# A weight stream whose bound on what is under way is counted in bytes instead of transfers

## The chip, the cores and the metric

The kernel runs on the eight cores of one Trainium2 chip. Every core runs the same program on its own 32 of the 256 positions, and every core reads the whole of the weights from HBM; nothing is exchanged between cores. The metric is the device time in microseconds of the slowest core. DMA transfers of weights are issued by the sequencer of SyncE (SP) and run on the core's 16 DMA engines; each transfer is split over all 16, and its semaphore reaches its full count, 16, when all of them have landed their parts.

## The reference

One residual block of a hybrid encoder, all in float32, with 256 positions and a model width of 2048:

```python
h = rmsnorm(x, norm_mix_pre[l])
proj = h @ w_in[l]                       # 2048 x 5136
c_a, c_g, z, xbc, dt_raw = jnp.split(proj, [...], axis=-1)
u = c_a * jax.nn.sigmoid(c_g)
u = causal_depthwise_conv(u, conv_dw_w[l], conv_dw_b[l])      # 31 taps
u = jax.nn.silu(layernorm(u, conv_ln_g[l], conv_ln_b[l]))
xbc = jax.nn.silu(causal_depthwise_conv(xbc, ssd_conv_w[l], ssd_conv_b[l]))  # 4 taps
...
y = ssd_chunked(xh, dt, a_head, bm, cm) + xh * ssd_d[l][:, None]
y = grouped_rmsnorm(y * silu(z)) * ssd_norm_w[l]              # written out in the reference
mix = jnp.concatenate([u, y], axis=-1) @ w_out[l]             # 2048 x 2048
x = x + rmsnorm(mix, norm_mix_post[l])
h = rmsnorm(x, norm_ffn_pre[l])
f = (jax.nn.silu(h @ w_gate[l]) * (h @ w_up[l])) @ w_down[l]  # width 5632
x = x + rmsnorm(f, norm_ffn_post[l])
```

## The kernel before, in words

All weights pass once through `ring`, a buffer in SBUF of `SLOTS` = 8 slots, each `UNIT` = 4096 float32 on each of 128 partitions, which is 2 MB. The list `stream` holds the 101 transfers in the order in which TensorE uses them; I number them from 0:

- 0 to 19: the input projection (`w_blocks`, `w_glu`, `w_c`, `w_z`), 2 MB each;
- 20 to 27: `w_out`, 2 MB each;
- 28 to 59: the first two passes of gate and up (`w_ffn`, 512 columns of each for each quarter of the array), 2 MB each;
- 60 to 75: the third pass, of 384 columns, 1.5 MB each (4096 elements would not divide evenly);
- 76 to 95: `w_down`, 2 MB each;
- 96 to 98: `w_last`, three single chunks of the down projection, 1 MB each;
- 99 and 100: `w_end`, the last chunk in two halves of 512 KB.

SP issues them one after another. Ahead of transfer n it waits for two things. One is that an earlier transfer has landed, which bounds how much is under way at once: before, this is transfer n − 3, whatever the sizes (`FLIGHT` = 3, so at most three transfers are under way). The other is that TensorE is done with transfer n − 8, whose slot n takes (`multiplied`). Each slot has a semaphore `unit_loaded[n % 8]`, so in the listings below the number behind `unit_loaded` is the awaited transfer's number modulo 8.

TensorE waits for each transfer, multiplies it, and increments `multiplied`. VectorE and ScalarE work between the products: convolutions, scan and norms in the input projection's time, SwiGLU between the passes. After the last half of the down projection there is a short serial end: squares on ScalarE (L451), the sum over the quarters on TensorE (L897), root, reciprocal, the residual sum on VectorE (L698), and two stores of 128 KB, one issued by SP (L292) and one by ScalarE.

Nothing but SP's waits decides when a transfer starts. The DMA engines take the parts of successive transfers in the order of issue, each engine by itself, so one engine may be at transfer n while another is still at n − 1; the bound on what is under way is also a bound on how far apart they can get.

Of the kernel before, what the change touches and what calls it, by code (L numbers as in the profile page):

```python
# [53 lines left out]

UNIT = 4096
SLOTS = 8
FLIGHT = 3
GLU_K = UNIT // (2 * DC)
GLU_UNITS = KC // GLU_K
C_K = UNIT // (GROUPS * P)  # L60
# [35 lines left out]
def build(nc, x_win, x_own, params, post, w_dt, w_glu, w_c, w_blocks, w_z, w_out, w_ffn, w_down, w_last, w_end, out):  # L96
    ctx = ExitStack()
    with ctx:
# [140 lines left out]
        stream = [({"glu": w_glu, "c": w_c, "block": w_blocks, "z": w_z}[kind][n], UNIT) for kind, n in MIX_ORDER]  # L239
# [3 lines left out]
        for w, (_, width), k in zip(w_ffn, PASSES, PASS_K):  # L243
            AT_FFN.append(len(stream))
            stream += [(w[n], k * 2 * TILES * width) for n in range(KC // k)]
# [2 lines left out]
        stream += [(w_last[n], D) for n in range(DOWN_SINGLE)]  # L248
        stream += [(w_end[half], D // 2) for half in range(2)]

        SEG_BANKS = HEADS * OWN // BANK
        ACT_TURNS = (1, 4, 6)
        DVE_TURNS = tuple(q for q in range(2 * KC // 4) if q not in ACT_TURNS)
# [25 lines left out]
        @block.sync  # L279
        def _(sp):  # L280
            for h in range(WH):
                sp.dma_start(x_rows[:, h, :], x_win[h * P:(h + 1) * P, :]).then_inc(x_loaded[h], 16)  # L282
            sp.dma_start(dt_cols[:, :, :], w_dt).then_inc(dtw_loaded, 16)
            for n, (src, size) in enumerate(stream):
                if n >= FLIGHT:
                    landed = n - FLIGHT
                    sp.wait_ge(unit_loaded[landed % SLOTS], 16 * (landed // SLOTS) + 16)
                if n >= SLOTS:
                    sp.wait_ge(multiplied, n - SLOTS + 1)
                sp.dma_start(ring[:, n % SLOTS, 0:size], src).then_inc(unit_loaded[n % SLOTS], 16)  # L290
            sp.wait_ge(out_made, 1)
            sp.dma_start(out[:, 0:RW // 2], h_row[:, 0:RW // 2]).then_inc(stored, 16)  # L292
            sp.wait_ge(stored, 16 * 2)
# [45 lines left out]
        def _(act):  # L339
# [59 lines left out]
            for h in range(WH):  # L399
                act.activation(decay[:, h].rearrange("p e t -> p (e t)"),  # L400
                               ps[:, 4 + SEG_BANKS * h:4 + SEG_BANKS * (h + 1), :].rearrange("p b n -> p (b n)"),
                               ACT.Exp).then_inc(decay_made, 1)
# [44 lines left out]
            def row_squares(n, part, rows):  # L447

                sums, _, _ = row_stat(n)
                width = rows.shape[1]  # L450
                act.activation(sq_work[:, part * width:(part + 1) * width], rows, ACT.Square,  # L451
                               accum_out=sums[:, part:part + 1]).then_inc(sums_squared, 1)

            def row_root(n):
                _, rms, _ = row_stat(n)
                act.wait_ge(sums_joined, n + 1)
                act.activation(rms, ps[:, STAT_BANKS[n], n:n + 1], ACT.Sqrt, bias=eps, scale=1.0 / D).then_inc(rms_made, 1)
# [243 lines left out]
        def _(pe):  # L701
# [76 lines left out]
            def segments():  # L778

                pe.wait_ge(seg_rhs_made, 2)  # L780
                pe.wait_ge(post_taken, 1)
                for s in range(SEG_BANKS):
                    rhs = [seg_rhs[:, h, s * HEADS // SEG_BANKS:(s + 1) * HEADS // SEG_BANKS, :].rearrange("p e t -> p (e t)")
                           for h in range(WH)]
                    pe.matmul(ps[:, 4 + s, :], later[:, :], rhs[0], start=True, stop=False)
                    pe.matmul(ps[:, 4 + s, :], ones[:, :], rhs[1], start=False, stop=True)
                    last = pe.matmul(ps[:, 4 + SEG_BANKS + s, :], later[:, :], rhs[1], start=True, stop=True)
                last.then_inc(seg_done, 1)
# [262 lines left out]
```

## Time and profile before

| | us |
|---|---|
| time, median of 3 runs | 611.24 (603.09 to 612.78) |
| the profiled execution's own time | 604.12 |
| its span (first to last instruction, slowest core, core 3) | 602.3 |
| spans of the eight cores | 597.7 to 602.3 |
| TensorE (PE) busy in the span | 385.2 |
| VectorE (DVE) busy | 63.7 |
| ScalarE (ACT) busy | 54.5 |
| read from HBM by one core | 199.87 MB |
| mean rate over the span | 333 GB/s |

Times in the text are microseconds from the span's start on core 3, unless another core is named. Sizes in "MB" of a transfer are 1024 × 1024 bytes; the GB/s of the profile are 10^9 bytes a second. A view by windows gives, for a stretch of time, the busy time of each engine, TensorE's granted clock, the mean busy share of the 16 DMA engines, and the rate.

### The profile page before, as it was taken

What the parts mean: (1) busy time and instruction counts of PE and PEld (TensorE: products, weight loads), DVE (VectorE), ACT (ScalarE), POOL (GpSimd) and SP (SyncE); (2) the same over time, 40 slices, a digit from 0 to 9 for tenths busy, and PEclk for the clock granted to TensorE, in tenths of its full rate; (3) what the DMA queues carried; (4) which work ended last, traced back from release to release, by engine and by line L of the source; (5) the groups of instructions that cost most, each with busy time, mean ns of one, the idle gap of its engine ahead of it and who ended that gap; (6) DMA issues with size and microseconds to landing.
All of it is one profiled execution on the core that took longest, in us unless ns stands there. A gap on an engine that the chain in (4) does not pass through costs nothing.

```text
span 602.3 us, 5638 instructions; the slowest of 8 cores (597.7 to 602.3 us)
## 1 busy us (share of the span) xinstructions
PE 385.2 (64%) x2541; PEld 171.7 (29%) x2541; DVE 63.7 (11%) x117; ACT 54.5 (9%) x107; POOL 5.5 (1%) x26
## 2 busy tenths in 40 slices
PE   2899999999974655646464645544543645544554
PEld 2757658587721101001010101010110312211222
DVE  1341011476301000000000000000000000000001
ACT  4142011221411100000000000000000100000000
POOL 3000000000000000000000000000000000000000
PEclk9999999999986656565677575787576765767768
DMA  8999999999999999999999999999999999999984
GB/s 267 336 346 334 348 341 347 344 331 337 339 344 342 338 344 345 341 337 342 347 343 342 341 344 342 339 332 337 335 339 341 342 344 342 330 346 336 335 293 163
DMA packets 15583, 200.49 MB, mean 333 GB/s; under 512 B 1732, under 2 KB 2244, under 8 KB 2632
## 3 DMA queue, kind: packets, MB, share of 16 engines
q1 hardware_dynamic: 15120, 199.50, 97.3%
q10 hardware_dynamic: 440, 0.64, 0.4%
q8 instruction: 20, 0.33, 0.2%
q14 instruction: 3, 0.02, 0.0%
HBM read 199.87 MB, written 0.26 MB: 332 GB/s over the span
## 4 chain that ended last, share of the span: by engine, by line
DMA 99%; SPq 0%; PE 0%; issue 0%; ACT 0%; DVE 0%; DVEq 0%
DMA ring<-in_w_ffn 46%; DMA ring<-in_w_down 21%; DMA ring<-in_w_glu 13%; DMA ring<-in_w_out 6%; DMA ring<-in_w_blocks 3%; DMA ring<-in_w_z 3%; DMA ring<-in_w_c 3%; DMA ring<-in_w_last 2%; DMA ring<-in_w_end 1%; SPq L282 0%; PE ps L888 0%; PE ps L897 0%; SPq L290 0%; ACT sq_work L451 0%; DVE h_row L698 0%
## 5 line engine op out<-in xcount | busy, mean ns | idle before, releaser
L946 PE MATMUL ps<-ring,h_t 128*32 128x512 f32 (+1 forms) x768 | 140.9, 876 | 122.4 <-DMA ring<-in_w_ffn 121.6
L888 PE MATMUL ps<-ring,hid_t 128*32 128x256 f32 x704 | 70.3, 566 | 63.6 <-DMA ring<-in_w_down 59.9
L946 PEld LDWEIGHTS ps<-ring,h_t 128*32 128x32 f32 x768 | 26.3, 143 | 234.9 <-DMA ring<-in_w_ffn 183.2
L770 PE MATMUL ps<-x_t,ring 128*128 128x256 f32 x384 | 84.8, 380 | 0.0
L770 PEld LDWEIGHTS ps<-x_t,ring 128*128 128x128 f32 x384 | 72.4, 190 | 12.0 <-issue 2.5
L888 PEld LDWEIGHTS ps<-ring,hid_t 128*32 128x32 f32 x704 | 29.4, 153 | 104.5 <-DMA ring<-in_w_down 56.8
L685 DVE TENSOR_TENSOR hidden<-ps,silu_gate 128x512 f32<-128x512 f32 (+1 forms) x3 | 1.9, 647 | 263.0 <-PE ps L946 263.0
L748 PE MATMUL ps<-ring,x_t 128*64 128x512 f32 x128 | 28.3, 595 | 0.0
L479 ACT ACTIVATE silu_gate<-ps 128x512 f32<-128x512 f32 (+1 forms) x3 | 1.7, 563 | 239.0 <-PE ps L946 239.0
L888 PE MATMUL ps<-ring,y_t 128*32 128x512 f32 x64 | 11.6, 866 | 8.5 <-DMA ring<-in_w_out 8.0
L576 DVE SCALAR_TENSOR_TENSOR xs_t<-x_pad,par,xs_t 128x256 f32<-128x256 f32 x24 | 11.6, 485 | 47.7 <-ACT x_pad L382 47.1
L716 PE MATMUL ps<-ident,x_rows 128*128 128x128 f32 x32 | 7.1, 415 | 12.4 <-DVE x_rows L497 12.4
L692 DVE TENSOR_TENSOR scaled<-ps,post_g 128x256 f32<-128x256 f32 x2 | 0.8, 425 | 133.8 <-ACT sq_work L451 133.8
L451 ACT ACTIVATE sq_work<-ps 128x256 f32<-128x256 f32 (+1 forms) x3 | 1.4, 456 | 145.5 <-PE ps L888 145.5
L748 PEld LDWEIGHTS ps<-ring,x_t 128*64 128x64 f32 x128 | 8.8, 137 | 17.7 <-issue 17.7
L716 PEld LDWEIGHTS ps<-ident,x_rows 128*128 128x128 f32 x32 | 6.5, 225 | 12.8 <-issue 11.2
L549 DVE TENSOR_TENSOR taps_prod<-u_near,par 128x992 f32<-128x992 f32 x8 | 9.5, 1189 | 3.5 <-ACT u_near L410 3.3
L553 DVE TENSOR_REDUCE u<-taps_prod 128x32 f32<-128x992 f32 x8 | 9.5, 1186 | 0.3
L380 ACT ACTIVATE xs_t<-ps,par 128x256 f32<-128x256 f32 x8 | 4.5, 566 | 46.7 <-PE ps L770 46.7
L825 PE MATMUL ps<-ring,x_t 128*32 128x256 f32 x128 | 7.5, 381 | 0.0
L888 PE MATMUL ps<-ring,u 128*32 128x512 f32 x64 | 7.5, 595 | 0.0
L758 PE MATMUL ps<-ring,x_t 128*64 128x256 f32 x64 | 7.3, 381 | 0.0
(149 smaller groups left out, 139.4 us busy)
## 6 DMA issues: line engine op xcount, KB each, us to landing
ring<-in_w_ffn SPq DMA_DIRECT2D x32, 2048.0 KB, 18.5
ring<-in_w_down SPq DMA_DIRECT2D x20, 2048.0 KB, 18.7
ring<-in_w_ffn SPq DMA_DIRECT2D x16, 1536.0 KB, 14.1
ring<-in_w_glu SPq DMA_DIRECT2D x8, 2048.0 KB, 19.0
ring<-in_w_out SPq DMA_DIRECT2D x8, 2048.0 KB, 18.7
ring<-in_w_blocks SPq DMA_DIRECT2D x6, 2048.0 KB, 18.7
ring<-in_w_z SPq DMA_DIRECT2D x4, 2048.0 KB, 18.7
ring<-in_w_c SPq DMA_DIRECT2D x2, 2048.0 KB, 19.1
```

Of the source, the lines that this page charges most:

```text
L380: act.activation(dst, src, ACT.Identity, bias=pcol("xb", i), scale=pcol("xw", i * TAPS4 + TAPS4 - 1)).then_inc(x_first, 1)
L549: dve.tensor_tensor(taps_prod[:, :, :], windows(u_near[:, b, at:at + 1], [1, OWN], [1, TAPS]), pcol("dw_w", b * TAPS, TAPS).unsqueeze(1).t ...
L553: dve.tensor_reduce(u[:, b, :], taps_prod[:, :, :], AXIS_X, ALU.add).then_inc(conv_done, 1)
L576: dve.scalar_tensor_tensor(dst, x_pad[:, m % 2, k:k + WIN], pcol("xw", i * TAPS4 + k), dst, ALU.mult, ALU.add).then_inc(x_tap, 1)
L685: dve.tensor_tensor(hidden[:, i % 2, 0:width], ps[:, pass_banks(i)[1], 0:width], silu_gate[:, i % 2, 0:width], ALU.mult).then_inc(hid_made, 1)
L716: last = pe.transpose(ps[:, q, i * P:(i + 1) * P], x_rows[:, h, (k0 + i) * P:(k0 + i + 1) * P], ident[:, :])
L748: last = pe.matmul(near_tile(NB * g + b, j), x_t[:, k, WIN - NEAR:WIN], w[:, i, g, b, j, :], start=(k == 0), stop=(k == KC - 1))
L758: last = pe.matmul(near_tile(C_BANK, j)[:, 0:CW], x_t[:, k, WIN - NEAR:WIN], w[:, i, j, :], start=(k == 0), stop=(k == KC - 1))
L770: last = pe.matmul(ps[:, block_bank(m), 0:WIN], w[:, b, k, :], x_t[:, k, :], start=(k == 0), stop=(k == KC - 1))
L825: last = pe.matmul(tile(Z_BANK, j)[:, 0:GPT * GW], x_t[:, k, WIN - OWN:WIN], w[:, i, j * GPT * GW:(j + 1) * GPT * GW], start=(k == 0), sto ...
L888: last = pe.matmul(tile(bank, j)[:, 0:width], chunk, w[:, i, j, b, :], start=(first and i == 0), stop=(final and i == len(chunks) - 1))
L946: last = pe.matmul(tile(pass_banks(i)[g], j)[:, 0:width], h_t[:, k, :], w[:, q, g, j, :], start=(k == 0), stop=(k == KC - 1))
```

## The change

The bound is counted in elements for each partition. `must_have_landed(n)` goes back from transfer n, n itself included, as long as the sizes together stay within the bound, and returns the first one that no longer fits: that one must have landed. The bound is three units (6 MB) for most of the stream and two units (4 MB) for its last `LATE` = 15 transfers, numbers 86 to 100.

```diff
 UNIT = 4096
 SLOTS = 8
-FLIGHT = 3
+FLIGHT = 3 * UNIT
+LATE_FLIGHT = 2 * UNIT
+LATE = 15
...
+        def must_have_landed(n):
+
+            flight = LATE_FLIGHT if n >= len(stream) - LATE else FLIGHT
+            size = 0
+            while n >= 0 and size + stream[n][1] <= flight:
+                size += stream[n][1]
+                n -= 1
+            return n
...
             for n, (src, size) in enumerate(stream):
-                if n >= FLIGHT:
-                    landed = n - FLIGHT
+                landed = must_have_landed(n)
+                if landed >= 0:
                     sp.wait_ge(unit_loaded[landed % SLOTS], 16 * (landed // SLOTS) + 16)
                 if n >= SLOTS:
                     sp.wait_ge(multiplied, n - SLOTS + 1)
```

Worked out from the sizes, 26 of the 101 waits change:

| transfers | waited for before | now | largest amount under way before, now |
|---|---|---|---|
| 0 to 62 | n − 3 | n − 3 | 6 MB, 6 MB |
| 63 to 75 (`w_ffn`, 1.5 MB) | n − 3 | n − 4 | 4.5 MB, 6 MB |
| 76 to 85 (`w_down`) | n − 3 | n − 3 | 6 MB, 6 MB |
| 86 to 95 (`w_down`) | n − 3 | n − 2 | 6 MB, 4 MB |
| 96 (`w_last`) | 93 | 94 | 5 MB, 3 MB |
| 97 and 98 (`w_last`) | 94 and 95 | the same | 4 and 3 MB, the same |
| 99 and 100 (`w_end`) | 96 and 97 | 95 | 2.5 and 2 MB, 3.5 and 4 MB |

SP's queue at the start of the third pass, before. The first row is transfer 60; each row waits for the transfer three ahead of it.

```order
L290 DMA ring<-in_w_ffn 128x3072 [waits multiplied,unit_loaded1]
L290 DMA ring<-in_w_ffn 128x3072 [waits multiplied,unit_loaded2]
L290 DMA ring<-in_w_ffn 128x3072 [waits multiplied,unit_loaded3]
L290 DMA ring<-in_w_ffn 128x3072 [waits multiplied,unit_loaded4]
L290 DMA ring<-in_w_ffn 128x3072 [waits multiplied,unit_loaded5]
```

The same place now. Rows that wait for the same transfer are merged (x2):

```order
L301 DMA ring<-in_w_ffn 128x3072 [waits multiplied,unit_loaded1]
L301 DMA ring<-in_w_ffn 128x3072 [waits multiplied,unit_loaded2]
L301 DMA ring<-in_w_ffn 128x3072 [waits multiplied,unit_loaded3] x2
L301 DMA ring<-in_w_ffn 128x3072 [waits multiplied,unit_loaded4]
L301 DMA ring<-in_w_ffn 128x3072 [waits multiplied,unit_loaded5]
```

Transfers 62 and 63 are both released by the landing of 59, and from there each goes out one landing earlier than before.

SP's queue at the end of the stream, before, from transfer 94 on:

```order
L290 DMA ring<-in_w_down 128x4096 [waits multiplied,unit_loaded3]
L290 DMA ring<-in_w_down 128x4096 [waits multiplied,unit_loaded4]
L290 DMA ring<-in_w_last 128x2048 [waits multiplied,unit_loaded5]
L290 DMA ring<-in_w_last 128x2048 [waits multiplied,unit_loaded6]
L290 DMA ring<-in_w_last 128x2048 [waits multiplied,unit_loaded7]
L290 DMA ring<-in_w_end 128x1024 [waits multiplied,unit_loaded0]
L290 DMA ring<-in_w_end 128x1024 [waits multiplied,unit_loaded1]
```

The same place now:

```order
L301 DMA ring<-in_w_down 128x4096 [waits multiplied,unit_loaded4]
L301 DMA ring<-in_w_down 128x4096 [waits multiplied,unit_loaded5]
L301 DMA ring<-in_w_last 128x2048 [waits multiplied,unit_loaded6] x2
L301 DMA ring<-in_w_last 128x2048 [waits multiplied,unit_loaded7]
L301 DMA ring<-in_w_end 128x1024 [waits multiplied,unit_loaded7] x2
```

The 2 MB transfers (from 86 on) now wait for the transfer two ahead. The landing of 94 releases 96 and 97 together, and that of 95 releases 98, 99 and 100 together. The instructions of all other engines are the same, in the same order.

## Rows read from the trace of the kernel before

**Rows 1.** The page: engines' busy time, and the chain's shares.

```profile
PE 385.2 (64%) x2541; PEld 171.7 (29%) x2541; DVE 63.7 (11%) x117; ACT 54.5 (9%) x107; POOL 5.5 (1%) x26
...
DMA 99%; SPq 0%; PE 0%; issue 0%; ACT 0%; DVE 0%; DVEq 0%
```

**Rows 2.** Waits of TensorE from 451 to 597: us in total, times, longest.

```profile
PE ps L888 <- DMA ring<-in_w_down: 59.9, 20, 5.3
PE ps L888 <- DMA ring<-in_w_last: 2.6, 2, 1.8
```

**Rows 3.** Waits of SP over the span: us in total, times, longest.

```profile
SPq L290 <- DMA ring<-in_w_ffn: 253.0, 48, 6.9
SPq L290 <- DMA ring<-in_w_down: 116.3, 20, 7.7
...
SPq L289 <- PE ps L770: 3.5, 3, 2.7
```

**Rows 4.** The chain in order of time: start, us, what.

```profile
195.40 19.76 DMA ring<-in_w_ffn
...
381.03 14.45 DMA ring<-in_w_ffn
395.48 0.02 issue
395.50 14.05 DMA ring<-in_w_ffn
...
451.39 15.55 DMA ring<-in_w_down
...
562.12 18.63 DMA ring<-in_w_down
580.75 0.02 issue
580.76 10.27 DMA ring<-in_w_last
591.04 0.02 issue
591.05 5.65 DMA ring<-in_w_end
```

**Rows 5.** Stages of core 3: last columns are clock, DMA share, GB/s.

```profile
200.00:380.00 180.00, 100.13 (x480) 17.48 (x472) 0.69 (x1) 1.20 (x2) 0.00 (x0) 0.61 1.00 343
382.00:450.00 68.00, 34.46 (x244) 7.89 (x236) 0.69 (x1) 1.20 (x2) 0.00 (x0) 0.71 0.99 336
470.00:530.00 60.00, 31.26 (x299) 12.19 (x291) 0.00 (x0) 1.98 (x3) 0.00 (x0) 0.64 1.00 338
530.00:580.00 50.00, 25.27 (x256) 10.81 (x256) 0.00 (x0) 0.00 (x0) 0.00 (x0) 0.70 1.00 340
580.00:597.00 17.00, 10.88 (x124) 5.12 (x128) 0.21 (x1) 0.48 (x2) 0.00 (x0) 0.73 0.65 231
```

**Rows 6.** DMA from 580 to 602, in 40 slices of 0.55 us.

```profile
DMA  8764667998700067499998998952000000000480
GB/s 283 313 238 194 164 179 268 432 372 328 328 15 30 30 89 149 134 328 372 387 343 328 395 395 313 402 238 60 30 15 0 0 0 0 0 0 0 164 296 17
...
out_rows<-h_row SPq DMA_DIRECT2D x1, 128.0 KB, 1.8
```

**Rows 7.** SP's issues at the end: start, us, what.

```profile
574.72 11.61 SPq L290 DMA_DIRECT2D ring<-in_w_last  x3
588.54 2.84 SPq L290 DMA_DIRECT2D ring<-in_w_end  x2
```

**Rows 8.** Core 3 at the start of the third pass, by windows of 4 us.

```profile
380.00:384.00 4.00, 2.94 (x16) 0.59 (x16) 0.00 (x0) 0.00 (x0) 0.00 (x0) 0.62 0.88 312
...
388.00:392.00 4.00, 1.97 (x16) 0.45 (x12) 0.69 (x1) 0.32 (x1) 0.00 (x0) 0.50 0.95 326
```

**Rows 9.** Issues from 200 to 380 and in the page: count, KB, us to landing.

```profile
ring<-in_w_ffn SPq DMA_DIRECT2D x28, 2048.0 KB, 18.5
...
ring<-in_w_ffn SPq DMA_DIRECT2D x16, 1536.0 KB, 14.1
```

**Rows 10.** The stretch from 580 to 597 on two other cores.

```profile
core 4: us, PE busy (x) PEld busy (x) DVE busy (x) ACT busy (x) POOL busy (x), PEclk, DMA share, GB/s
580.00:597.00 17.00, 11.77 (x128) 5.32 (x128) 0.42 (x1) 0.53 (x3) 0.00 (x0) 0.71 0.77 267
...
core 6: us, PE busy (x) PEld busy (x) DVE busy (x) ACT busy (x) POOL busy (x), PEclk, DMA share, GB/s
580.00:597.00 17.00, 8.30 (x100) 4.06 (x100) 1.89 (x5) 1.21 (x5) 0.00 (x0) 0.80 0.55 190
```

## The prediction, before the run

> **What bounds the kernel now.** I start with the chain of work that ended last. It is 99% DMA [rows 1]: one transfer lands, its landing releases the next issue after 0.02 us, and so on to the end [rows 4]. TensorE is busy 385.2 of 602.3 us, and from 451 on it stands waiting for nearly every transfer, 59.9 us for the 20 of `w_down` [rows 1, 2]. SP spends its time waiting for landings; its other wait, for a free slot, comes last only 3 times for 3.5 us, all in the input projection [rows 3]. So the stream is the kernel, and only two things can move the time: the rate at which the 16 DMA engines read, and how well the end of the stream is used.
>
> The rate is flat: 343 GB/s from 200 to 380, 336 in the 1.5 MB transfers, 338 and 340 behind them, with the 16 engines 99 to 100% busy [rows 5]. Then, from 580 to 597, the share is 0.65 and the rate 231 [rows 5]. This hole is where the change acts, so I look at it in slices of 0.55 us [rows 6], beside the issues [rows 7]. Transfer 97 is issued at 580.76, 98 as the third of the `w_last` row, at 574.72 + 11.61 − 0.33 = 586.00, 99 at 588.54, 100 at 591.05; so 95 lands at 586.0, 96 at 588.5, 97 at 591.05 and 100 at 596.70 [rows 4, 7] (0.33 is the length of one issue, the 11.61 holding the last one whole).
>
> From 586.05 to 587.7 almost nothing moves (15 to 30 GB/s) [rows 6], though 96 lands only at 588.5 and 97 at 591.05. One engine or two are still working there, and all the others have finished 96 and 97: they lead the last one by 591.05 − 586.05 = 5.0 us. Earlier the rate is down to 238 already at 581.1, as the leaders run out of 96, which lands 588.5 − 581.1 = 7.4 us later. So **the DMA engines are apart by 5 to 7.4 us**, and the last of them makes the landings. It never stands idle while a full transfer is queued on it. The same slices give the time from issue to data: issued 586.00, data from 587.7 (89 GB/s) and in full from 589.35, that is 1.7 to 3.3 us.
>
> **The change, part by part.** I make the sum against the profiled execution: span 602.3, own time 604.12.
>
> The chain's pieces for transfers 31, 61, 76 and 97 (every third transfer is in it) give the pace of the landings, which is the pace of the last engine. Piece n starts when n − 3 has landed, so from 195.40 to 381.03 thirty transfers of 2.097 MB land, 62.9 MB in 185.6 us: 339 GB/s. From 381.03 to 451.39 it is 59 to 73, 24.1 MB in 70.4 us: 343. From 451.39 to 580.76 it is 74 to 94, 43.0 MB in 129.4 us: 332 [rows 4]. The rates moved over about the same stretches are 343, 336 and 338 to 340 [rows 5]. So **where the bound was tight (4.5 MB), the leaders were held back and the last engine caught up; where it is loose, it falls behind.** In the third pass it gained 24.1 − 336 × 70.4 / 1000 = 0.48 MB on the mean, 1.4 us; the mean lost, against the 340 around it, 4 in 340 of 70 us, 0.8 us. Of the 2.2 us taken from the leaders' lead, the last engine got 1.4, two thirds. That price I use below.
>
> *Issues 63 to 75, one landing earlier.* The leaders no longer run dry where the small transfers begin; before, the share dips to 0.88 and 0.95 there [rows 8]. The sixteen are 25.17 MB: 74.9 us at 336 GB/s, 73.4 at 343, so up to 1.5 us gained [rows 5]. But the last engine isn't held up to the others any more: at a pace of 339 or 332 instead of 343 its 24.1 MB take 0.8 or 2.2 us longer. Gain to the mean and loss to the last engine about cancel, also because the late stretch closes the larger gap again; I take 0, with −1.5 and +2.2 as ends. The fourth transfer has a slot: there are eight, and TensorE is not among SP's releasers here [rows 3].
>
> *Issues 86 to 96, one landing later.* Now each engine has at most two transfers. When n − 2 lands, the last engine still has all of n − 1: 2.097 MB at 340 GB/s is 6.17 us, and the new one's data comes 1.7 to 3.3 us after issue. So the last engine is covered, with 2.9 to 4.5 us to spare; that cover is gone only for transfers below about 1.1 MB, of which this part has one, 96, and 97 goes out with it. The leaders lose: whoever is more than 2.9 to 4.5 us ahead stands idle until it isn't. The lead of 5 to 7.4 us, middle 6.2, is cut to about 3.7, once, near 515 to 520, and held there: 2.5 us, of which two thirds, **1.6 us**, go to the last engine, so that 95 lands so much earlier. The ends are 2.5 us gained, and, if only the leaders' idleness counts, what the tightest stretch of before lost in rate, 343 to 336, 2% of 10 × 6.17 = 62 us, 1.3 us lost. Behind the longer wait on SP nothing is queued but the stream itself; TensorE, which here waits for every landing, 3 us on average [rows 2], waits as now.
>
> *The end.* Issues 99 and 100 go out at the landing of 95, which is 2.5 and 5 us earlier against that landing, so no hole like the one at 586 opens, and the leaders end about 3.7 us before the last engine. The hole was not all waste. It is (340 − 231) × 17 us = 1.85 MB, 5.4 us at 340 GB/s; but from 586.00 to 596.70 the last engine did its share of 96 to 100, 4.19 MB in 10.7 us, which at 340 takes 12.3: with a third or more of the capacity idle it ran 13% faster, 1.6 us. Now it has company for all but its last 3.7 us, where a gain of 13% is 0.5. It **gives back 1.1 us**. The ends: all 1.6 given back, or, if an idle leader's bandwidth goes wholly to the last engine, the whole hole but the time that any last transfer takes (1.8 us for the store of 128 KB [rows 6]) regained, 3.6 us.
>
> Behind the last landing nothing changes: 602.3 − 596.7 = 5.6 us of products, norm and store.
>
> **Sum:** 0 − 1.6 + 1.1 = −0.5 us, span 601.8, own time 603.6. The change takes the leaders' lead away before the end instead of at it, and most of what that gives was had in the hole already.
>
> **From the profiled execution to the time.** Four executions are known: 603.1, 604.1, 611.2, 612.8. The profiled one is in the lower pair, the median of three in the upper, 1.2% above it, and I can't tell from one profile what separates them. The median of the next runs will lie in either. I place it between, (604.12 + 611.24) / 2 = 607.7, and take off 0.5: **607.2 us**. A measurement of this kernel tells a change from none at about 2%, some 12 us; every term above is below it.
>
> **Rivals.**
>
> 1. *The cores' engines share one supply, and a leader's idle time goes wholly to the last one.* Then the end gives its full 3.6 us and the third pass its 1.5: 607.7 − 5.1 = 602.6. For it: two thirds already go over in the third pass. Against it: the 13% in the hole, and core 3, which at 580 to 597 moved 231 while core 4 moved no more than 267 and core 6 190 [rows 5, 10]. The Trainium skill ("DMA: Bandwidth & Descriptors", Specifications) states a limit of about 358 GB/s for the HBM reads of one core, from a stack shared by two; by that rule the leaders' bandwidth should be free for the last engine. This case's 340 lies 5% under it, and the 13% with a third idle speaks for a limit of each engine as well.
>
> 2. *Slower: two under way are too few, and the time from issue to data comes on the path.* This happens if the last engine too has finished n − 1, or nearly, when n − 2 is seen landed; it decides from the point at which a transfer lasts less than those 1.7 to 3.3 us on an engine, or if the lead is no backlog but a delay that each transfer meets anew. Place: the 11 issues 86 to 96. Price: 11 × 2.5 = 27 us, so 635. For it: the 5 us of lead measured at 97 would be just such a delay. Against it: 96 and 97 were issued 6.0 us apart, at 574.72 and 580.76, and landed 2.5 us apart, which only a queued backlog on the last engine allows; and at 2 MB the cover is 6.17 us. The skill's same page (Latency and other measured facts) gives about 0.6 us from issue to first byte on this path; by it the sum's cover would be larger still, but the row has 1.7 and more under load.
>
> 3. *The lead of the engines is what spreads the times from 603 to 612.* Then holding them together late keeps every run near the lower pair: about 602.5. Nothing in the profile speaks for or against it, as the upper pair has none.
>
> 4. *The change does nothing.* 75 of 101 waits are as before. That gives 607.7, inside the forecast.
>
> **Chances.** Forecast (within 2 us of no change, with number 4): 0.68. Rival 1: 0.13. Rival 3: 0.10. Rival 2: 0.04 in full, 0.05 for a part of it that costs 3 to 10 us. Faster by over 2%: 0.04; within 2%: 0.91; slower by over 2%: 0.05. The range takes in both pairs of executions and the bounds: from the lowest, 603.1, less some 3 of rival 1, to the highest, 612.8, plus 1.3 and a part of rival 2: **600 to 616**.
>
> **What would show it.** Third pass: time to landing for 1.5 MB up from 14.1 to about 18.5 [rows 9], no dip at 380 to 392, the rate moved up from 336 to about 340, the landings' pace down from 343 to 339 or less. Late stretch: time to landing of the last ten `w_down` about 12.3 us instead of 18.7; one dip in the DMA share near 515 to 520; the rate around it 335 to 340 and the landings at least as fast. If the rate from 525 to 580 falls under 330, rival 2 is at work. The end: no slices of 15 to 30 GB/s between two issues; the last landing 11 to 12.3 us after that of 95 instead of 10.7. If it is under 10, rival 1 is right. I would be wrong with everything if the third pass's four transfers under way slow each other, or if the two pairs of run times have a cause that the bound touches.

## The result, and the profile after

The changed kernel takes 606.2 us, the median of 18 runs (602.56 to 616.81), against 601.88 for the kernel before in 18 runs. The ratio, from the runs that no disturbance marks, is 1.0055, with a 95% interval of 1.0035 to 1.0076: it is **slower by 3.3 us (2.1 to 4.6)**. That is within 2%, but clear of no change, and on the other side of the 0.5 us gained that I had forecast.

The profiled execution happens to be one of the quicker ones: 603.17 us, span 601.4 on core 6, the other cores 597.8 to 600.7. Its span is no longer than the 602.3 of before, so it shows how the time is spent, but not how much is lost; that takes many runs.

The chain is still the stream, and the rates answer to [rows 5]. First the chain's shares, then the stages of core 6 (last columns: clock, DMA share, GB/s), both of the kernel after:

```profile
DMA 98%; SPq 1%; PE 0%; issue 0%; ACT 0%; DVE 0%; DVEq 0%
```

```profile
200.00:380.00 180.00, 97.30 (x484) 17.05 (x479) 0.69 (x1) 1.19 (x2) 0.00 (x0) 0.65 1.00 342
382.00:450.00 68.00, 30.68 (x240) 7.42 (x236) 0.69 (x1) 1.19 (x2) 0.00 (x0) 0.80 0.99 344
470.00:510.00 40.00, 20.64 (x204) 8.33 (x208) 0.00 (x0) 0.43 (x2) 0.00 (x0) 0.64 1.00 334
510.00:530.00 20.00, 10.60 (x120) 4.57 (x116) 0.00 (x0) 0.00 (x0) 0.00 (x0) 0.76 0.94 318
530.00:580.00 50.00, 27.05 (x264) 11.40 (x260) 0.00 (x0) 0.00 (x0) 0.00 (x0) 0.64 1.00 336
580.00:597.00 17.00, 9.68 (x106) 4.05 (x98) 0.73 (x2) 0.95 (x4) 0.00 (x0) 0.80 0.73 259
```

The dip is where it was expected: 318 GB/s and a share of 0.94 from 510 to 530, where the bound goes from 6 to 4 MB and the leading engines stop. And the hole at the end is smaller, 259 GB/s instead of 231. The slices of 0.55 us from 580 on answer to [rows 6], SP's issues to [rows 7], and the chain's pieces, of the third pass and of the last stretch, to [rows 4]:

```profile
DMA  9799998998979798999998621000000000019300
GB/s 343 298 402 343 343 343 298 343 283 268 328 298 387 298 447 357 380 328 320 380 439 358 246 82 52 30 7 0 0 0 0 0 0 0 0 52 307 117 0 0
```

```profile
576.98 6.60 SPq L301 DMA_DIRECT2D ring<-in_w_last  x3
583.68 1.14 SPq L301 DMA_DIRECT2D ring<-in_w_end  x2
```

```profile
379.32 14.96 DMA ring<-in_w_ffn
...
449.65 14.77 DMA ring<-in_w_down
...
503.04 17.42 DMA ring<-in_w_down
520.48 12.94 DMA ring<-in_w_down
533.42 0.02 issue
533.43 12.87 DMA ring<-in_w_down
546.31 0.02 issue
546.32 12.14 DMA ring<-in_w_down
558.47 0.02 issue
558.48 11.81 DMA ring<-in_w_down
...
584.22 10.70 DMA ring<-in_w_end
594.92 0.14 issue
```

No slices of 15 to 30 GB/s stand between two issues any more, and with two transfers under way each lands 11.8 to 12.9 us after its issue, instead of 18.6 with three; 12.3 was expected. Transfer 95 lands at 583.24 and 100 at 584.22 + 10.70 = 594.92: 11.7 us for the last 4 MB, where before it was 10.7. In the third pass the dip is all but gone (a share of 1.01, 0.96 and 1.01 in the three windows of 4 us from 380 to 392 on core 6), the rate is 344 GB/s, and 1.5 MB land after 18.2 us instead of 14.1.

One sign that I had named is missing. The pace of the landings in the third pass was to fall from 343 GB/s to 339 or less, once the engines are no longer held together by the tighter bound. From the landing of 58 to that of 73 it takes 449.65 − 379.32 = 70.3 us, so it is still 343. The other signs are there. What isn't there is a gain.

Since stages differ from execution to execution, I use a second reading from here on. A trace has the 16 moments at which the DMA engines count up a transfer's semaphore, without saying which engine is which. From these come, for every core, the landing of each transfer and the **lag**, the time between the first and the last engine's part. The table has means over the eight cores, and for the two stretches at the end the range over the cores:

```
kernel (one profiled execution each)   59 to 75  85 to 95 (cores)      95 to 100 (cores)    lag at 85, 95
before                                 74.4      62.1 (61.0 to 63.7)   10.5 (9.9 to 10.9)   6.9  8.2
after                                  73.4      61.6 (60.4 to 62.8)   11.8 (11.3 to 12.3)  5.8  2.7
third pass only                        73.2      62.2 (60.5 to 63.3)   10.2 (9.9 to 10.5)   7.5  8.3
86 to 96 only                          73.5      62.4 (59.6 to 64.9)   11.8 (11.2 to 12.3)  5.7  2.7
99 and 100 only                        72.9      62.3 (61.2 to 63.1)   10.9 (9.9 to 11.9)   6.9  7.9
4 MB for the whole stream              74.1      61.4 (60.7 to 62.1)   12.0 (11.4 to 12.6)  1.8  2.6
8 MB up to 85                          73.6      61.7 (60.6 to 62.9)   10.4 (10.0 to 11.0)  9.4  8.1
8 MB for the last 15                   73.2      62.0 (61.3 to 63.2)   11.2 (10.2 to 12.0)  5.8  7.3
one under way, 86 to 95                73.7      84.7 (82.1 to 88.1)   12.6 (11.9 to 13.6)  5.7  1.3
the last 15 only                       72.8      63.0 (60.0 to 66.7)   11.6 (11.1 to 12.1)  5.4  3.5
the change again                       73.3      63.5 (59.6 to 65.5)   11.9 (10.3 to 12.6)  6.5  3.2
two under way, 40 to 59                74.1      62.2 (60.7 to 63.8)   10.8 (9.9 to 11.7)   4.7  6.3
97 to 100 one landing later            73.1      61.6 (60.7 to 62.4)   13.7 (12.6 to 14.7)  6.5  7.0
```

Microseconds. The first two rows say how the lead was read: I had it at 5 to 7.4 us from the hole, the landings give 8.2 us at 95 as the mean over the cores, and after the change it is 2.7, a little under the 2.9 to 4.5 that I had expected. Each row is one execution, and the rows with the same bound in a stretch show how far executions differ.

### The profile page after: what moved, and what is told of

Same layout as the page of the kernel before. It is cut to its first block, busy times and chain, and to the rows that moved or that the text cites. A ratio compares the mean times of both kernels' runs of the same rounds, so it can differ in the third digit from the quotient of the medians.

```text
span 601.4 us, 5638 instructions; the slowest of 8 cores (597.8 to 601.4 us)
## 1 busy us (share of the span) xinstructions
PE 377.8 (63%) x2541; PEld 169.6 (28%) x2541; DVE 63.5 (11%) x117; ACT 54.2 (9%) x107; POOL 5.5 (1%) x26
## 4 chain that ended last, share of the span: by engine, by line
DMA 98%; SPq 1%; PE 0%; issue 0%; ACT 0%; DVE 0%; DVEq 0%
DMA ring<-in_w_ffn 45%; DMA ring<-in_w_down 22%; DMA ring<-in_w_glu 13%; DMA ring<-in_w_out 6%; DMA ring<-in_w_c 3%; DMA ring<-in_w_z 3%; DMA ring<-in_w_blocks 3%; DMA ring<-in_w_end 2%; SPq L301 0%; PE ps L899 0%; PE ps L908 0%; SPq L293 0%; DVE h_row L709 0%; ACT sq_work L462 0%; SPq L294 0%
## 5 line engine op out<-in xcount | busy, mean ns | idle before, releaser
L957 PE MATMUL ps<-ring,h_t 128*32 128x512 f32 (+1 forms) x768 | 136.3, 850 | 125.4 <-DMA ring<-in_w_ffn 124.6
L587 DVE SCALAR_TENSOR_TENSOR xs_t<-x_pad,par,xs_t 128x256 f32<-128x256 f32 x24 | 11.6, 484 | 47.7 <-ACT x_pad L393 47.1
L899 PE MATMUL ps<-ring,y_t 128*32 128x512 f32 x64 | 9.4, 714 | 9.2 <-DMA ring<-in_w_out 8.7
L727 PE MATMUL ps<-ident,x_rows 128*128 128x128 f32 x32 | 5.6, 350 | 14.6 <-DVE x_rows L508 14.6
L727 PEld LDWEIGHTS ps<-ident,x_rows 128*128 128x128 f32 x32 | 5.0, 184 | 15.0 <-issue 12.9
## 6 DMA issues: line engine op xcount, KB each, us to landing
ring<-in_w_ffn SPq DMA_DIRECT2D x16, 1536.0 KB, 18.2
ring<-in_w_out SPq DMA_DIRECT2D x8, 2048.0 KB, 18.6
```

The lines of the kernel that those rows point to most:

```text
L587: dve.scalar_tensor_tensor(dst, x_pad[:, m % 2, k:k + WIN], pcol("xw", i * TAPS4 + k), dst, ALU.mult, ALU.add).then_inc(x_tap, 1)
L727: last = pe.transpose(ps[:, q, i * P:(i + 1) * P], x_rows[:, h, (k0 + i) * P:(k0 + i + 1) * P], ident[:, :])
L899: last = pe.matmul(tile(bank, j)[:, 0:width], chunk, w[:, i, j, b, :], start=(first and i == 0), stop=(final and i == len(chunks) - 1))
L957: last = pe.matmul(tile(pass_banks(i)[g], j)[:, 0:width], h_t[:, k, :], w[:, q, g, j, :], start=(k == 0), stop=(k == KC - 1))
```

## The experiments

All kernels differ from the changed one only in `must_have_landed`; `within(n, flight)` is its loop with the bound as a second argument. Each was timed 12 or 13 times beside the kernel before on the same chip, but the one with a single transfer under way only twice; three chips were used in all. "Mean of the cores" is the mean span of the eight cores over those timed runs, "slowest" the mean of each run's longest.

**One part at a time.** The third pass alone:

```diff
+            return within(n, FLIGHT) if n < AT_DOWN else n - 3
```

> Only the third pass is changed: transfers 63 to 75 are released by the landing of n - 4 (6 MB under way instead of 4.5), all other waits are those of before. Theory A (the loss of 0.55%, 3.3 us, comes from the last 15 transfers, where at most 4 MB are under way): this kernel is the same as before, or up to 1 us faster, since in the two profiled executions the stretch from the landing of 59 to that of 75 took 73.4 us with 6 MB against 74.5 with 4.5, mean over the cores. Theory B (the tight bound in the third pass held the engines together, and to loosen it is what costs): 2 to 3 us slower than before.

Measured: 1.0002 (0.998 to 1.0023). No effect is seen. The reading from two profiles that I had put into the expectation, 73.4 against 74.5 us, was one execution's chance: with the bound of before, six other kernels took 72.8 to 73.7 us for the same stretch and one 74.1; with 6 MB it is 73.2 to 73.4. **Theory B falls.**

Transfers 86 to 96 alone:

```diff
+            return n - 2 if AT_DOWN + 10 <= n <= AT_DOWN + DOWN_FULL else n - 3
```

> Only transfers 86 to 96 are changed: each waits for the landing of n - 2 instead of n - 3 (4 MB under way). The third pass and the last two half transfers wait as before. Theory A: it carries the whole loss, 3 us or more slower than before, ratio 1.005 or more. Theory B: same as before or up to 0.5 us faster (my prediction had 1.6 us gained here and 1.1 given back at the end).

Measured: 1.002 (0.9989 to 1.0052). The interval holds no change as well as 3 us. The cores' mean is clearer: 598.8 us against 597.3 of before, 1.5 us more, about half of what theory A had. And the table says where: 95 to 100 takes 11.8 us instead of 10.5, although 99 and 100 wait as in before. So the last 4 MB take longer when the engines come to them close together, even with 99 and 100 issued as before. In this trace, too, the stretch from 85 to 95 took longest on two neighbouring cores, 64.0 and 64.9 us on cores 2 and 3.

The last two transfers alone:

```diff
+            return AT_DOWN + DOWN_FULL - 1 if n >= len(stream) - 2 else n - 3
```

> Only the last two transfers (two halves of 512 KB) are changed: both are released by the landing of 95, instead of 96 and 97. Theory A and B: same as before within 0.5 us, since the last engine, which makes the landings, has its backlog in either case. Theory C (the end is where the loss sits: more transfers compete with the last engine): 1 us or more slower.

Measured: 1.0025 (1.000 to 1.0051), mean of the cores 598.4 against 597.3, 1.1 us more. The interval touches no change, but the mean moved by more than the 0.5 us that A and B allowed. In the trace cores 4 to 7 do the last 4 MB in 9.9 to 10.4 us, but cores 0 to 3 in 11.4 to 11.9. That fits theory C: the transfers issued early go to engines that have nothing to do and would otherwise leave the last one alone. It is one trace, though, and its mean of 10.9 us lies only just above the 10.2 to 10.8 of the four kernels with the end of before.

**The 4 MB bound for the whole stream.**

```diff
+            return within(n, LATE_FLIGHT)
```

> The 4 MB bound holds for the whole stream, 101 transfers instead of 15. Theory A, if the cost is one for each transfer under the tight bound: 101 / 15 x 3.3 = 22 us slower. If the cost of A comes only where the bound tightens (one cut of the leaders' lead), or if it isn't in the tight bound at all (B, C): within 4 us of before, and perhaps faster, because the engines are never apart.

Measured: 1.009 (1.0055 to 1.0126), 5.4 us, not 22. So the cost is not one for each transfer. It is also more than the 4 us that I had set as the most otherwise, though the interval begins at 3.3. The cores' mean rose by 3.4 us and the slowest core by 5.6: the cores drifted apart. The stage from 200 to 380 shows it on three cores (last columns: clock, DMA share, GB/s):

```profile
core 4: us, PE busy (x) PEld busy (x) DVE busy (x) ACT busy (x) POOL busy (x), PEclk, DMA share, GB/s
200.00:380.00 180.00, 96.65 (x483) 17.98 (x486) 2.03 (x4) 2.70 (x4) 0.00 (x0) 0.66 1.00 336
core 5: us, PE busy (x) PEld busy (x) DVE busy (x) ACT busy (x) POOL busy (x), PEclk, DMA share, GB/s
200.00:380.00 180.00, 98.96 (x473) 17.95 (x473) 2.03 (x4) 2.74 (x4) 0.00 (x0) 0.61 1.00 333
core 6: us, PE busy (x) PEld busy (x) DVE busy (x) ACT busy (x) POOL busy (x), PEclk, DMA share, GB/s
200.00:380.00 180.00, 100.45 (x492) 18.28 (x495) 1.38 (x2) 1.52 (x3) 0.00 (x0) 0.63 1.00 344
```

Cores 4 and 5 read at 336 and 333 GB/s where core 6 has 344: 2 to 3% of 180 us are 4 to 6 us.

**More under way instead of less.**

```diff
+            return within(n, 4 * UNIT) if n < AT_DOWN + 10 else n - 3
```

> 8 MB under way for transfers 0 to 85 (wait for n - 4, or n - 5 in the third pass), the last 15 as before. Theory D (a looser bound helps because no engine and no core is ever held back by another): 1 to 3 us faster than before. Theory E (the third bound of before is already loose enough, the rate is that of the supply): same as before within 1 us; the lead of the fastest engines over the last one grows by some us, and the hole at the end with it.

Measured: 1.0014 (0.999 to 1.0038), mean of the cores 598.6 against 598.5. That speaks for theory E: the gain of 1 us or more that D had is outside the interval, and the mean did not move. The lag grew to 9.4 us at transfer 85 without an effect on the time that can be seen.

```diff
+            return within(n, 4 * UNIT) if n >= AT_DOWN + 10 else n - 3
```

> The change turned round: the last 15 transfers with 8 MB under way instead of 6, and the small ones released early (99 and 100 with the landing of 93). All others as before. Theory A (a tight bound late is what costs, in the stretch itself): same as before or 1 us faster, with the leaders ending further ahead. Theory C (to release the last small transfers earlier costs, by competition with the last engine, as the run with the ends alone hints with +1.5 us): 1 to 2 us slower than before.

Measured: 1.002 (1.0001 to 1.0039), so 1.2 us, as C had it, though the interval barely leaves out no change; the cores' mean rose by 0.7 us. With the lag still 7.3 us at 95, the last 4 MB take 11.2 us instead of 10.5. The small transfers released early thus seem to cost something by themselves, in this run and in the one before with 99 and 100 alone. This kernel also has more under way from 86 on, which was not tried apart.

**One transfer under way**, the price of my rival 2:

```diff
+            return n - 1 if AT_DOWN + 10 <= n < AT_DOWN + DOWN_FULL else n - 3
```

> Only one transfer under way for 86 to 95 (each waits for the landing of the one before it). It measures what rival 2 of the prediction would have cost: the time from issue to data and from data to landing now lies on the path ten times. With 1.7 to 3.3 us from issue to data, and something for the landing, 2.5 to 4 us each: 25 to 40 us slower. If two under way had already had part of this on their path, this kernel would be only about 20 us slower.

Measured: 629.0 us in two runs, 1.0407 (1.0366 to 1.0448). The ten transfers take 84.7 us instead of 62.1, 2.3 us more each, at the lower end of what I expected. With two under way hardly any of this is on the path: 0.06 us each, if all of the difference in the means worked out below is of this kind (62.6 against 62.0 us for the ten). The DMA line of this kernel from 520 to 600 on core 6, in slices of 2 us, shows a gap behind each transfer:

```profile
DMA  5108893279627963896389506990589379935993
GB/s 221 82 16 156 336 401 164 49 279 451 270 41 303 442 262 49 344 393 262 49 336 434 238 0 188 426 418 16 131 377 410 131 115 393 410 131 115 385 410 147
```

**The last 15 alone**, the change without its third pass:

```diff
+            return within(n, LATE_FLIGHT) if n >= len(stream) - LATE else n - 3
```

> The change without its third pass: only the last 15 transfers follow the 4 MB bound (86 to 96 one landing later, 99 and 100 released by 95). Theory A and C together (the late stretch 2.0 us and the ends 1.6 us, as the two runs apart gave): 3 to 4 us slower than before, as the whole change. If the third pass has a part in the loss after all, this kernel is clearly less than 3 us slower.

Measured: 1.0019 (0.9985 to 1.0053); mean of the cores 600.4 against 598.5, 1.9 us more. That is less than the 3 to 4 us that I had expected, and by my own words a sign that the third pass has a part in the loss. But the interval reaches to 3.2 us, and the third pass alone was 1.0002, so the run does not decide it. In its trace cores 0 to 3 took 64.0 to 66.7 us from the landing of 85 to that of 95, and cores 4 to 7 60.0 to 62.4: the tight stretch hit one half of the chip. Core 1, the slowest of them, from 525 to 580:

```profile
525.00:580.00 55.00, 27.97 (x256) 11.31 (x256) 0.00 (x0) 0.00 (x0) 0.00 (x0) 0.53 0.94 320
```

**The change again**, with the spans of all cores of both kernels.

> The changed kernel itself, beside before on one chip, with the spans of all cores of both. Expected: 1.003 to 1.008 again. If the loss is the same on every core (the end: 11.8 us instead of 10.4 from the landing of 95 to that of 100), the mean over the cores is about 1.4 us longer and the slowest core by no more. If the tight bound now and then costs single pairs of cores rate, as the profile of the run with the last 15 alone showed (cores 0 to 3: 64.0 to 66.7 us for the ten transfers instead of 60 to 62), the slowest core is about 3 us longer and the mean 2.

Measured: 1.0035 (1.0004 to 1.0066). Mean of the cores 599.75 against 597.61, **2.1 us more**; slowest core 603.17 against 600.52, **2.65 us more**. The slowest core's rise is nearer to the 3 us of the second case than to the 1.4 of the first. Again the tight stretch cost only some cores, as the windows from 525 to 580 show:

```profile
core 1: us, PE busy (x) PEld busy (x) DVE busy (x) ACT busy (x) POOL busy (x), PEclk, DMA share, GB/s
525.00:580.00 55.00, 29.58 (x288) 12.66 (x288) 0.00 (x0) 0.00 (x0) 0.00 (x0) 0.66 0.99 321
...
core 5: us, PE busy (x) PEld busy (x) DVE busy (x) ACT busy (x) POOL busy (x), PEclk, DMA share, GB/s
525.00:580.00 55.00, 31.33 (x303) 13.02 (x299) 0.00 (x0) 0.00 (x0) 0.00 (x0) 0.59 0.99 338
...
core 7: us, PE busy (x) PEld busy (x) DVE busy (x) ACT busy (x) POOL busy (x), PEclk, DMA share, GB/s
525.00:580.00 55.00, 27.52 (x264) 11.32 (x268) 0.00 (x0) 0.00 (x0) 0.00 (x0) 0.61 1.00 321
```

**Two under way in the middle**, where the end has no part in it.

```diff
+            return n - 2 if 40 <= n < 60 else n - 3
```

> Two transfers under way (wait for n - 2) for the twenty transfers 40 to 59 only, in the middle of the stream; everything from 60 on as before, the end too. It puts the price of my prediction to the test where the end has no part in it: with two thirds of what the leaders lose going to the last engine, the landing of 59 comes 1.5 to 2 us earlier than in before. With none of it, the landing of 59 is at the same time as in before (28 to 59 in 191 us, mean over the cores), the lead has shrunk from about 7 us to 3 and grows again behind it, and the time is the same or 1 us slower.

Measured: 1.0069 (1.004 to 1.0098), 4.2 us slower where 1 us was the most that I had expected; mean of the cores 2.5 us more. Here the price on which my sum rested can be seen by itself. The landings of 28 to 59 took 191.3 us against 191.0: nothing came 1.5 to 2 us earlier. And within it, cores 0 and 1 needed 121.0 and 123.1 us for 40 to 59, the other six 115.7 to 118.1. These six have a mean of 116.7 us; in the ten traces whose bound is three transfers up to there the mean is 116.5, from 115.5 to 117.2. So even the cores that lost nothing gained nothing, though their lag at 59 was down to 3.0 us. The windows of cores 1 and 2 from 265 to 385, where the bound is tight, and from 400 to 580, where it isn't:

```profile
core 1: us, PE busy (x) PEld busy (x) DVE busy (x) ACT busy (x) POOL busy (x), PEclk, DMA share, GB/s
265.00:385.00 120.00, 57.83 (x296) 10.67 (x292) 0.69 (x1) 1.19 (x2) 0.00 (x0) 0.70 0.98 322
400.00:580.00 180.00, 93.10 (x815) 32.50 (x819) 0.56 (x1) 3.07 (x5) 0.00 (x0) 0.66 1.00 344
core 2: us, PE busy (x) PEld busy (x) DVE busy (x) ACT busy (x) POOL busy (x), PEclk, DMA share, GB/s
265.00:385.00 120.00, 65.41 (x320) 11.44 (x312) 0.69 (x1) 1.19 (x2) 0.00 (x0) 0.63 1.00 343
400.00:580.00 180.00, 91.22 (x823) 32.43 (x819) 0.56 (x1) 2.47 (x4) 0.00 (x0) 0.69 1.00 344
```

Core 1 reads at 322 GB/s under the tight bound and at 344 behind it, and its neighbour core 0 at 332 and 345.

**The ends one landing later**, the opposite of the change's end:

```diff
+            return n - 2 if n > AT_DOWN + DOWN_FULL else n - 3
```

> The opposite of the ends released early: transfers 97 to 100 wait for n - 2, one landing later than before, all others as before. If the idle leaders at the end are what makes the last engine faster (10.4 us for 4 MB there), it is at least as fast here, and the time is the same as before. If it is slower by 1 us or more, the start of the small transfers (1.7 to 3.3 us from issue to data) has come on the path, and the end of before was the best of the three.

Measured: 1.007 (1.0039 to 1.0102), 4.2 us slower, and the last 4 MB took 13.7 us. Chain and DMA line of this kernel on core 4 (the slices of 0.55 us from 580 on):

```profile
571.63 14.14 DMA ring<-in_w_last
585.77 0.02 issue
585.79 5.85 DMA ring<-in_w_last
591.64 0.02 issue
591.66 5.37 DMA ring<-in_w_end
```

```profile
DMA  1110110547999978999897189400000000000003
GB/s 74 60 45 30 60 45 15 89 134 268 387 462 402 358 119 328 447 402 432 298 387 298 60 328 387 156 22 15 15 30 0 0 0 0 0 0 0 0 0 115
```

For 3.8 us only stragglers run. The last 4 MB take longer than the 12.3 us that they need at 340 GB/s. That fits the expectation's second case, in which the start of the small transfers has come on the path. Three versions of the end are thus measured: a landing earlier (10.9 to 11.2 us for the last 4 MB), as before (10.2 to 10.8), a landing later (13.7). Before had the best.

## Why the prediction was wrong

**What bounds the kernel, and how the engines stand to each other: right.** The stream is 98% of the chain, the DMA engines are apart, a tighter bound brings them together (8.2 to 2.7 us), and with 2 MB transfers the start of a transfer comes on the path, 2.3 us each, only with one under way.

**Issues 63 to 75, taken at 0: the right number, but not by the right sum.** 1.0002 for this part alone. I had a gain to the mean and a loss to the last engine cancel each other. The loss did not come: the pace of the landings is 343 GB/s in both kernels. Nor did a gain: the landings of 59 to 75 take 73.2 to 73.4 us with the new bound and 72.8 to 74.4 with the old one. The ends of −1.5 and +2.2 were too wide.

**The end, 1.1 us given back: right**, 1.3 us measured (11.8 against 10.5), and 11.6 to 12.0 us in all five kernels that reach the end with the engines close together (12.6 for the one under way). The cause fits too: the hole of before is no loss. While the leaders idle, the last engine does its share of 4 MB in 10.5 us. The lead that a kernel has at 95 and the time from there on go against each other in the table: with a lag of 7.9 to 8.3 us it is 10.2 to 10.9, with 2.6 to 3.5 it is 11.6 to 12.0. What I had as the trigger, that 99 and 100 go out earlier, is not needed for it: with 86 to 96 alone changed it is the same 11.8 us.

**Issues 86 to 96, 1.6 us gained: this step failed.** Its price, that two thirds of what the leaders lose go to the last engine, fails three times over. Its sum counts one thing twice: the last engine's 1.4 us were measured against a mean that had itself slowed by 0.8; against the 340 GB/s around it, its 343 are 0.6 us of its own, out of a lead cut by 1.4. Its source was core 3 of one execution, as the difference of two rates that each vary by 1% and more from core to core: on the eight cores of before the stretch from 59 to 75 took 73.1 to 75.5 us. And the tight bound was not what made the landings quicker there: with 6 MB under way their pace in the third pass is the same 343 (as a mean over the cores, 342 in before and 343 to 346 in the three traces with 6 MB there).

The runs put in its place: from 85 to 95 it takes 61.6, 62.4, 63.0 and 63.5 us in the four kernels that tighten the bound there, a mean of 62.6, against 61.6 to 62.3, a mean of 62.0, in the seven that leave it at 6 MB or more. (The kernel with 4 MB for the whole stream has no lead left to cut there, and takes 61.4.) So some 0.6 us seems to be lost where 1.6 was to be gained. With one execution a kernel the 0.6 is not clear of zero, but the gain is clearly absent, and this though the lag was cut by 5.5 us (8.2 to 2.7), twice the 2.5 that I had reckoned with. This error of 2.2 us is most of the difference between my −0.5 and the 2.1 us by which the cores' mean rose. I had such a loss within my bounds (1.3 us) and chose the other side.

**What the loss is, and how far that is shown.** It falls on some cores, not on all: about 64 to 67 us on two to five of them, 60 to 63 on the rest, in the three traces that caught it; the profiled execution of the change itself did not. The time is that of the slowest core, so it can count for more than its mean: 4.0 us against 2.5 with the twenty tight transfers in the middle. The 2.65 against 2.1 in the change run again is within the scatter, and with the last 15 alone the slowest core rose by 1.5 and the mean by 1.9. That a tight bound costs time is shown by the timed runs with 4 MB in the middle and for the whole stream, and that the affected cores have their rate back behind it (322 and 344 GB/s) by one trace.

Why they lose it is not shown. My reading was that an engine is slow for a while now and then, and that the third transfer is the store from which the others go on meanwhile; with two, everyone waits for it. Engines that wait are idle, so the DMA share should fall with the rate. On core 1 of the last 15 alone it does: 320 GB/s at a share of 0.94, and a lag that stayed at 4.9 us. The packets of 16 KB between 525 and 580 took 0.77 us there on average; on the cores of before it is 0.76 to 0.77. In the change run again it doesn't: cores 1 and 7 moved 321 GB/s with their engines busy for 0.99 and 1.00 of the time. There the packets of 16 KB themselves took longer, 0.81 us against 0.77 on cores 4 and 5. So there are two kinds of loss, and my reading can account for one of them. What makes the packets slower, and why a neighbouring core is mostly hit as well, stays open.

**The rivals.** Rival 1 (the last engine gets all of what the leaders leave, 3.6 us more at the end) is out: in the hole of before the last engine took 10.5 us for what takes 12.3 at 340 GB/s, 1.8 us less, and with the hole closed the end got longer, not shorter. The Trainium skill ("DMA: Bandwidth & Descriptors", Specifications) states a limit of about 358 GB/s for the HBM reads of one core. If nothing but such a limit bound the engines, a leader's idle time would have been the last engine's gain; the runs show a part of it at the end, where most engines idle, and nothing in the stretch where a few do.

Rival 2 named the right side, but at 27 us instead of 3; its own case, one under way, measured 25 us in all. I had written that it is at work if the rate from 525 to 580 falls under 330 GB/s. In the profiled execution of the change it is 333 to 338 on all cores, in the change run again 321 to 324 on three of them. On cores 1 and 7 the engines were busy all the same, which speaks against a wait for the next transfer. With the share of 0.94 on core 1 of the last 15 alone such a wait is possible, so a small part of rival 2 isn't ruled out. Rival 3 is out as well, and the opposite holds: the cores' spans spread more, not less. On the chip of the repeated change the standard deviation of the four pairs' means within a run is 1.2 us in before and 1.75 with the change (mean over the timed runs).

**From the profile to the time.** 607.2 was forecast and 606.2 measured, but that is luck. I put the kernel before at 607.7, between two pairs of executions, and its median over 18 runs is 601.9. Three runs were too few to say where the middle was, and the profiled execution (604.1) was the better guess. An error of 5.8 us upward in the starting point made up for one of 3.8 downward in the change: the forecast moved by 0.5 us down, the kernel by 3.3 up.

No version tried beats the kernel before. The third pass alone equals it.

## What to carry to other kernels

The bound on what is under way decides how far DMA engines may get apart; here it was no cost that they were. Keep it as loose as slots allow at least up to the point where more changes nothing (here 6 MB; 8 MB gave the same). A tighter one cost single cores time in this kernel, and the slowest core sets the time. Idle DMA engines at the end of a stream are no waste either, as long as the last engine has work: look at what its own share takes before you fill the hole. And a price taken as the difference of two rates on one core of one execution should be read on all cores before a sum rests on it.

## What the runs showed of the hardware that I had not expected

- With most of the other engines done or idle, the last engine reads its share of 4 MB in 10.2 to 10.9 us, against 11.6 to 12.0 when all arrive together: about a tenth less time.
- Under a bound of 4 MB single cores ran for 55 to 120 us at 320 to 326 GB/s, others at the same time at 338 to 343, and with the DMA share still between 0.94 and 1.00. The share alone would not have shown it.
- With three transfers of 2 MB under way the first and the last DMA engine of a core drifted 7 to 8 us apart by the end of the stream, and with two they were 2.6 to 3.5 us apart there. The drift cost nothing that these runs could see.
- One 2 MB transfer at a time costs 8.5 us each, 2.3 more than in a queue of two or three.
